# Residual decoder layer on 8 cores: the down projection in two token parts with weights cast in DRAM, and earlier issue of transposes and transfers

## The edit

- A1: the transposes of block b+1 go between the k/v product of block b and the next product, and the u products of the first half run four blocks behind.
- A2: one product is placed between the first scores. The GpSimd queue casts w_down from fp32 to bf16 into a DRAM tensor (wdb) in 32 pieces of 256 rows, 18 in A2 and 14 in B1.
- A3: the load of mixT for tile i+2 is issued when tile i's last product is done, ahead of that tile's stores; the first five loads of up weights are issued during the last tile.
- B2: all 2048 output columns at once, for tokens of blocks 0 to 7 and then for blocks 8 to 16. Weights come as bf16 from wdb on the SyncE queue, 4 MB each, 16 loads; activations are loaded 40 times instead of 80. f0d and its stores and fetches are gone; x1b has two buffers instead of three, un three instead of four.

```diff
...
+    Z = Place(nc, ring_at - 16 * NTOK * 2, end)
+    facc = Z("facc", [128, 9, D], F32)
+    Z.at = ring_at + 2 * 8192
+    un = Z("un", [128, 3, 8, 512], BF16)
+    x1b = Z("x1b", [128, 2, D], F32)
+    assert Z.at <= U.at
+    Z.at = U.at
+    wd = Z("wd", [128, 2, 8, D], BF16)
...
-    A1 = []
-    for b in range(6):
-        A1 += [("T", b), ("kv", b)]
-    for b in range(6):
-        A1 += [("u", 0, b)]
-    for b in range(6, NB):
-        A1 += [("T", b), ("kv", b), ("u", 0, b)]
+    A1 = [("T", 0)]
     for b in range(NB):
-        A1 += [("u", 1, b)]
+        A1.append(("kv", b))
+        if b + 1 < NB:
+            A1.append(("T", b + 1))
+        if b >= 4:
+            A1.append(("u", 0, b - 4))
+    A1 += [("u", 0, b) for b in range(NB - 4, NB)] + [("u", 1, b) for b in range(NB)]
...
+    def cast_down(r):
+
+        rows = slice(256 * r, 256 * r + 256)
+        nc.gpsimd.dma_start(out=wdb[rows, :], in_=w_down[rows, :]).then_inc(*M.up("wdb", r, 16))
...
+            if n >= 6:
+                cast_down(n - 6)
...
         pe.wait_ge(*M.at("maskb", 0))
         gemm("q", 0)
+        scores(0, 0)
         gemm("q", 1)
-        scores(0, 0)
         scores(0, 1)
+        gemm("q", 2)
         trans(0, 0)
         for s in range(NS):
-            if s + 2 < NS:
+            if 0 < s < NS - 2:
                 gemm("q", s + 2)
...
+    def load_wu(n):
+        nc.gpsimd.dma_start(out=wu[:, n % NW], in_=w_up_v[:, :, n * 256:(n + 1) * 256]).then_inc(*M.up(f"wu{n % NW}", n, 16))
+
...
         for b0, nb in MT:
+            if b0 + nb == NB:
+
+                for n in range(NW):
+                    pool.wait_ge(*M.at("o_full", (NB - 1, n // 2) if n < 4 else (b0 - 1, 3)))
+                    load_wu(n)
             for b in range(b0, b0 + nb):
...
-        for b in range(NB):
-            sp.wait_ge(*M.at("res", b))
-            nc.sync.dma_start(out=x1d[blk(b), :], in_=xo[:, b % 2, :]).then_inc(*M.up(f"x1st{b % 2}", b, 16))
-            i = tile_of[b]
-            if b == MT[i][0] and i >= 1 and i + 1 < len(MT):
-                l0, ln = MT[i - 1]
-                sp.wait_ge(*M.at("o_full", (l0 + ln - 1, 3)))
-                load_mix(i + 1)
-            if b + 2 < NB:
-                load_x(b + 2)
+        for i, (b0, nb) in enumerate(MT):
+            if i + 2 < len(MT):
+                sp.wait_ge(*M.at("o_full", (b0 + nb - 1, 3)))
+                load_mix(i + 2)
+            for b in range(b0, b0 + nb):
+                sp.wait_ge(*M.at("res", b))
+                nc.sync.dma_start(out=x1d[blk(b), :], in_=xo[:, b % 2, :]).then_inc(*M.up(f"x1st{b % 2}", b, 16))
+            for b in range(b0, b0 + nb):
+                if b + 2 < NB:
+                    load_x(b + 2)
...
     def pool_b1():
-        for n in range(32):
-            if n < NW:
-
-                pool.wait_ge(*M.at("o_full", (NB - 1, n // 2 if n < 4 else 3)))
-            else:
-                pool.wait_ge(*M.at("wu_free", n - NW))
-            nc.gpsimd.dma_start(out=wu[:, n % NW], in_=w_up_v[:, :, n * 256:(n + 1) * 256]).then_inc(*M.up(f"wu{n % NW}", n, 16))
+        for n in range(NW, 32):
+            pool.wait_ge(*M.at("wu_free", n - NW))
+            load_wu(n)
+            if 8 <= n < 22:
+                cast_down(n + 10)
...
     UN = [(4 * j, 4) for j in range(4)] + [(16, 1)]
-    DOWN = [(n, j) for n in range(14) for j in range(5)] + [(14, 0)]
-    for _j in range(1, 5):
-        DOWN += [(14, _j), (15, _j - 1)]
-    DOWN += [(15, 4)]
+    DOWN = []
+    for part, tiles in enumerate(((0, 1), (2, 3, 4))):
+        DOWN += [(8 * part + kb, j) for kb in range(6) for j in tiles]
+        for j in tiles:
+            DOWN += [(8 * part + 6, j), (8 * part + 7, j)]
+    last_of = {n: i for i, (n, j) in enumerate(DOWN)}
+    fs = lambda b: b if b < 8 else b - 8
 
     def load_u(i):
         n, j = DOWN[i]
         kb = n % 8
         b0, nb = UN[j]
-        if i >= 4:
-            sp.wait_ge(*M.at("un_free", i - 4))
-        if n < 8:
-            for ff in range(8 * kb, 8 * kb + 8):
-                sp.wait_ge(*M.at(f"ust{ff % 4}", ff))
-        nc.sync.dma_start(out=un[:, i % 4, :, 0:nb * 128], in_=ud[8 * kb:8 * kb + 8, :, b0 * 128:(b0 + nb) * 128].rearrange("c p t -> p c t")).then_inc(*M.up(f"un{i % 4}", i, 16))
+        if i >= 3:
+            sp.wait_ge(*M.at("un_free", i - 3))
+        else:
+            sp.wait_ge(*M.at("wu_free", 27 + i))
+        for ff in range(8 * kb, 8 * kb + 8):
+            sp.wait_ge(*M.at(f"ust{ff % 4}", ff))
+        nc.sync.dma_start(out=un[:, i % 3, :, 0:nb * 128], in_=ud[8 * kb:8 * kb + 8, :, b0 * 128:(b0 + nb) * 128].rearrange("c p t -> p c t")).then_inc(*M.up(f"un{i % 3}", i, 16))
+
+    def load_wd(n):
+        if n >= 2:
+            sp.wait_ge(*M.at("wd_free", n - 2))
+        kb = n % 8
+        nc.sync.dma_start(out=wd[:, n % 2], in_=wdb_v[:, 8 * kb:8 * kb + 8, :]).then_inc(*M.up(f"wd{n % 2}", n, 16))
 
     def sp_b1():
         for ff in range(64):
             sp.wait_ge(*M.at("u_done", ff))
             nc.sync.dma_start(out=ud[ff], in_=ut[:, ff % 4, :]).then_inc(*M.up(f"ust{ff % 4}", ff, 16))
-            if 40 <= ff < 44:
-                load_u(ff - 40)
+            if ff == 50:
+                sp.wait_ge(*M.at("wdb", 31))
+                sp.wait_ge(*M.at("h2T", (NB - 1, 1)))
+                sp.wait_ge(*M.at("x1st0", NB - 1))
+                sp.wait_ge(*M.at("x1st1", NB - 2))
+                load_wd(0)
+                load_wd(1)
+            if ff in (58, 60, 62):
+                load_u((ff - 58) // 2)
 
 
...
-            sp.wait_ge(*M.at("y", b))
-            nc.sync.dma_start(out=yrows(b), in_=x1b[:, b % 3, :]).then_inc(*M.up(f"yst{b % 3}", b, 16))
+                sp.wait_ge(*M.at(f"yst{b % 2}", b - 2))
+            nc.sync.dma_start(out=x1b[:, b % 2, :], in_=x1d[blk(b), :]).then_inc(*M.up(f"x1b{b % 2}", b, 16))
...
+            if i + 3 < len(DOWN):
+                load_u(i + 3)
+            if i == last_of[n] and n + 2 < 16:
+                load_wd(n + 2)
+            if i == 2:
+                for f in range(60, 64):
+                    sp.wait_ge(*M.at(f"ust{f % 4}", f))
                 fetch(0)
                 fetch(1)
...
+            if n % 8 == 7:
                 for b in range(b0, b0 + nb):
-                    put_y(b)
-                    if b + 2 < NB:
-                        fetch(b + 2)
...
+                        if 8 <= b < 16:
+                            act.wait_ge(*M.at("y", b - 8))
+                        nc.scalar.activation(out=facc[:, fs(b), q * 512:(q + 1) * 512], in_=bank[m % 8][:], func=AF.Copy).then_inc(*M.up("d_copy", m))
...
+            dve.wait_ge(*M.at("gmlp", 0))
+            nc.vector.scalar_tensor_tensor(out=facc[:, fs(b), :], in0=facc[:, fs(b), :], scalar=stat[:, 2, b:b + 1], in1=gmlp[:], op0=ALU.mult, op1=ALU.mult).then_inc(*M.up("fg", b))
+            dve.wait_ge(*M.at(f"x1b{b % 2}", b))
+            dve.wait_ge(*M.at("fg", b))
+            nc.vector.tensor_tensor(out=x1b[:, b % 2, :], in0=facc[:, fs(b), :], in1=x1b[:, b % 2, :], op=ALU.add).then_inc(*M.up("y", b))
...
+                if kb == 7 and b not in (0, 1, 8, 9):
+                    finish(b - 2)
+            if n == 7 and b0 + nb == 8:
+                finish(6)
+                finish(7)
+        finish(NB - 2)
...
```

More of the change, by code:

```diff
@@ L176, in build_once @@
     wob = dt("wob", [D, D], "Internal", BF16)
+    wdb = dt("wdb", [D_FF, D], "Internal", BF16)
     x1d = dt("x1d", [NTOK, D], "Internal")
     ud = dt("ud", [64, 128, NTOK], "Internal", BF16)
-    f0d = dt("f0d", [NTOK, 1024], "Internal")
     w_in_v = w_in.rearrange("(kc p) n -> p kc n", p=128)
     w_up_v = w_up.rearrange("(kc p) n -> p kc n", p=128)
-    w_down_v = w_down.rearrange("(kc p) n -> p kc n", p=128)
+    wdb_v = wdb.rearrange("(kc p) n -> p kc n", p=128)
     base, end = 16512, nc.sbuf_usable_end
@@ L194, in build_once @@
     so = P("so", [128, 2, 4], F32)
+    wpool_at = P.at
     wpool_sb = P("wpool_sb", [128, 4, 2, 512], BF16)
@@ L258, in build_once @@
     rt = U("rt", [128, 3, 436], F32)
[L259 to L265, removed]
-    gmlp = Z("gmlp", [128, D], F32)
[L267 to L271, removed]
+    Z = Place(nc, ring_at - 16 * NTOK * 2, end)
+    facc = Z("facc", [128, 9, D], F32)
+    gmlp = Z("gmlp", [128, D], F32)
+    Z.at = ring_at + 2 * 8192
[4 more added lines that the diff above has]
+    wd = Z("wd", [128, 2, 8, D], BF16)
+    djunk = nc.alloc_sbuf_tensor_at("djunk", [128, 2, D], BF16, offset=wpool_at)
     bank = [nc.alloc_psum_tensor(f"bank{i}", [128, 512], F32) for i in range(8)]
@@ L368, in sp_a1 @@
                     load_x(b + 2)
-                if b > 6 and (b - 1) % 4 == 3:
-                    put_pooled(0, (b - 1) // 4)
             elif p[0] == "kv":
@@ L375, in sp_a1 @@
                 half = p[1]
-                if half == 0 and b == 5:
-                    put_pooled(0, 0)
+                if half == 0 and b > 0 and b % 4 == 0:
+                    put_pooled(0, b // 4 - 1)
```

(79 more changed lines are left out.)

## What the kernel has to compute

```python
def decoder_layer(x, attn_fn, u_hist, pos0, norm_attn_pre, norm_attn_post, w_in, w_pool,
                  pool_scale, w_out, norm_mlp_pre, norm_mlp_post, w_up, w_down):
    h = rmsnorm(x, norm_attn_pre)
    q, k, v, u, ga, gp = split_proj(h, w_in)          # 2048 -> 7680
    a, k_state, v_state = attn_fn(q, k, v)            # window 128, 32 heads on 4 kv heads, sinks
    p, u_state = pool_branch(u_hist, u, pos0, w_pool, pool_scale)
    mixed = jax.nn.sigmoid(ga) * a + jax.nn.sigmoid(gp) * p
    x = x + rmsnorm(jnp.einsum('btd,de->bte', mixed, w_out), norm_attn_post)
    h2 = rmsnorm(x, norm_mlp_pre)
    f = jnp.einsum('btf,fd->btd', jnp.square(jax.nn.relu(jnp.einsum('btd,df->btf', h2, w_up))), w_down)
    x = x + rmsnorm(f, norm_mlp_post)
    return x, k_state, v_state, u_state
```

## Where the time went without the edit

| what | us |
|---|---|
| median of 3 runs | 3699.53 |
| lowest, highest run | 3609.82, 3839.06 |
| the profiled execution's own time | 3597.31 |
| its span on the slowest core | 3596.3 |
| TensorE busy in it | 3304.6 (92%) |
| VectorE, ScalarE, GpSimd busy | 1506.9, 928.2, 190.8 |

### Profiler output for the unedited kernel

How to read it: one execution, slowest core, us unless ns; L and a number is a source line. 1 busy time by engine, 2 the same in 40 slices (tenths; PEclk the granted TensorE clock), 3 DMA queues, 4 the chain that set the end, 5 groups by cost and what they waited for, 6 DMA issues and landing times.

```text
span 3596.3 us, 51800 instructions; the slowest of 8 cores (3581.9 to 3596.3 us)
## 1 busy us (share of the span) xinstructions
PE 3304.6 (92%) x19364; PEld 1639.6 (46%) x19364; DVE 1506.9 (42%) x2566; ACT 928.2 (26%) x2179; POOL 190.8 (5%) x316
## 2 busy tenths in 40 slices
PE   5888999999999977777999999999999999999984
PEld 2444444444444443334555555555544444444431
DVE  3424677677676733442222222222124445133356
ACT  2213555555555522221111111111210002200011
POOL 1000000000000001110000000000000000000011
PEclk9999999999999998888999999999999999999997
DMA  9338325324241153348433333535134355544579
GB/s 193 101 74 136 51 40 68 63 45 68 44 61 22 58 185 117 117 136 109 76 73 73 73 73 73 120 73 96 52 97 123 103 128 169 151 116 105 159 228 295
DMA packets 321906, 372.71 MB, mean 104 GB/s; under 512 B 54686, under 2 KB 279454, under 8 KB 310188
## 3 DMA queue, kind: packets, MB, share of 16 engines
q0 software_dynamic: 165440, 112.66, 22.9%
q1 hardware_dynamic: 156220, 256.73, 22.4%
HBM read 387.32 MB, written 107.47 MB: 138 GB/s over the span
## 4 chain that ended last, share of the span: by engine, by line
PE 83%; DMA 5%; DVE 5%; ACT 2%; issue 2%; SPq 1%; POOL 0%; DVEq 0%; ACTq 0%; POOLq 0%
PE bank L1144 26%; PE bank L1270 24%; PE bank L667 17%; PE bank L1047 6%; PE bank L445 5%; DMA f0b<-f0d 2%; PE bank L711 2%; DMA mixT<-mixd 1%; ACT Sm L805 1%; PE bank L743 1%; PE bank L688 1%; DVE nm L890 1%; DVE Sm L887 1%; DMA wa<-w_in 1%; DVE Pn L902 1%
## 5 line engine op out<-in xcount | busy, mean ns | idle before, releaser
L1270 PE MATMUL bank<-wd,un 128*128 128x512 bf16 x4352 | 944.5, 380 | 28.0 <-DVE facc L1320 26.9
L1144 PE MATMUL bank<-hT,wu 128*128 128x436 bf16 (+1 forms) x5120 | 943.6, 348 | 26.5 <-DMA wu<-w_up 26.5
L667 PE MATMUL bank<-hT,ring 128*128 128x512 bf16 (+1 forms) x3840 | 752.8, 351 | 3.0 <-DVE tb L913 1.6
L1144 PEld LDWEIGHTS bank<-hT,wu 128*128 128x128 bf16 x5120 | 501.0, 98 | 468.5 <-issue 29.4
L1270 PEld LDWEIGHTS bank<-wd,un 128*128 128x128 bf16 x4352 | 426.5, 98 | 545.9 <-issue 36.2
L1320 DVE TENSOR_TENSOR facc<-bank,facc 128x512 f32<-128x512 f32 x476 | 324.5, 690 | 520.2 <-PE bank L1270 520.2
L1174 DVE TENSOR_TENSOR ut<-rt 128x436 bf16<-128x436 f32 (+1 forms) x320 | 195.7, 612 | 764.2 <-ACT rt L1157 764.2
L667 PEld LDWEIGHTS bank<-hT,ring 128*128 128x128 bf16 x3840 | 336.7, 99 | 336.3 <-issue 18.3
L1157 ACT ACTIVATE rt<-bank 128x436 f32<-128x436 f32 (+1 forms) x320 | 170.6, 533 | 793.4 <-PE bank L1144 793.4
L805 ACT ACTIVATE Sm<-Sm,nm 128x257 f32<-128x257 f32 x544 | 270.1, 498 | 309.4 <-DVE nm L890 309.4
L1047 PE MATMUL bank<-wo,mixT 128*128 128x512 bf16 x1088 | 252.9, 395 | 72.2 <-DMA mixT<-mixd 70.1
(11 more groups left out here) (105 smaller groups left out, 1591.3 us busy)
## 6 DMA issues: line engine op xcount, KB each, us to landing
un<-ud SPq DMA_DIRECT2D x64, 1024.0 KB, 6.2
ud<-ut SPq DMA_DIRECT2D x64, 544.0 KB, 3.0
wu<-w_up POOLq DMA_DIRECT2D x32, 1024.0 KB, 11.4
wd<-w_down POOLq DMA_DIRECT2D x16, 2048.0 KB, 15.9
ring<-w_in POOLq DMA_DIRECT2D x24, 1024.0 KB, 12.5
x1d<-xo SPq DMA_DIRECT2D x17, 1024.0 KB, 5.1
x1b<-x1d SPq DMA_DIRECT2D x17, 1024.0 KB, 10.3
xin<-xp SPq DMA_DIRECT2D x16, 1024.0 KB, 7.3
```

The costliest lines, as they stand in the source:

```text
L667: ins = nc.tensor.matmul(out, lhsT=ring[:, slot(n), k, cl * 128:(cl + 1) * 128], rhs=hT[:, k, tok], start=(k == 0), stop=(k == 15))
L1144: ins = nc.tensor.matmul(bank[n % 6][:, 0:w], lhsT=wu[:, fp % NW, k, f * 128:(f + 1) * 128], rhs=hT[:, k, t0:t0 + w], start=(k == 0), stop ...
L1270: ins = nc.tensor.matmul(bank[m % 8][:], lhsT=un[:, i % 4, k, (b - b0) * 128:(b - b0 + 1) * 128], rhs=wd[:, n % 2, k, q * 512:(q + 1) * 51 ...
```

## A guess before measuring

TensorE, busy in 92% of the span, was taken to set the pace. Gains of 119 us less 10 for B2 gave 109, a span near 3485; the forecast said 3505 us, range 3445 to 3610, since the median after may lie above its span.

## Timing with the edit

The edit saved 4.5% of the run time.

| what | before | after |
|---|---|---|
| median, us | 3654.68 (4 runs, 3603.32 to 3839.06) | 3442.05 (4 runs, 3437.51 to 3445.43) |
| profiled execution: own time, span | 3597.31, 3596.3 | 3440.31, 3439.2 |
| TensorE busy | 3304.6 (92%) | 3274.3 (95%) |

The kernel is faster: 0.9548 of the time before, 95% interval 0.9534 to 0.9561. Some executions of this and of other kernels here ran well above the others of the same kernel; every ratio leaves them out, a median does not. The stages are compared in the two traces, whose spans differ by 157.1 us.

The account below looks back on a forecast made before the run.

Parts of the forecast that it names:

- TensorE sets the pace and only its idle time and slow products can be won: Whole kernel: TensorE is busy in 92% of the span, no product is removed, so only idle time and slow products can shrink.
- Out projection, 57 us of waits plus 15 of clock: A3: of 70.1 us mixT waits all but the first, 12.8, go; products at 217 instead of 232 ns return about 15.
- Up weights, 22 us: Before the up projection: the 26.5 us wait for up weights shrinks to about 4, as 21 us of products remain at issue.
- First stage, 20 us: A1: 16 waits on hT sum to 35.7 us; early ones are already hidden behind the u weights' load, so 20 count.
- Start of attention, 5 us: A2: its new start gives about 5 us.
- Down projection, 10 us longer: B2: some 35 us come back, but slower weight loads and y's pace make the stage about 10 us longer.
- waits on VectorE and the crowded end, 35 us back: B2: the 26.9 us wait on facc and the crowded end (DMA share 0.94) give back some 35 us.
- the eighth and sixteenth weight load: B2: these 4 MB loads, 25 or 41 us each, have a step of only 28 us; 5 us lost at each.
- the load at the change of token parts: B2: it stands in the SyncE queue behind y stores of tile 0, which wait on x1b fetches through two buffers; 25 us lost.
- the pace at which y fetches x1b: B2: y's pace of one fetch per block costs 10 us.
- The casts cost nothing: A2 and B1: casts writing 32 MB fall where DMA share is 0.36 and 0.43, and should cost nothing.
- The way to slower: B2: if a step's 6 MB took 80 us instead of 55, 14 steps lose 350 us: about 3835; slower overall given 0.03.

## Afterwards

### Why the prediction was right in its direction and too low in its gain

The kernel became 157 us faster (span 3596.3 to 3439.2), and the main cause is the out projection stage: 105.9 of the 157.1 us. It was not short of DMA bandwidth: its DMA engines were busy for 0.39 of the time over six tiles, and for 0.59 over the tiles of the changed kernel. Its SyncE queue issued the load of each tile's inputs behind the store of the residual, at the tile's end, and TensorE stood still at the start of seven tiles, 12.77 us at one and 9.34 to 10.27 at the others. With that order alone changed in the old kernel, the waits on these loads fell from 70.1 to 1.7 us, the same products took 239.3 us instead of 252.9, the stage fell by 80.1 us, and the kernel took 0.977 of its time. The other 26 us of the stage are the wait for the first up weights, 30.2 us in that kernel and 4.0 in the changed one, where they are loaded during the last tile. That part is read from the two traces; no kernel had this change alone.

Point by point:

- **TensorE sets the pace and only its idle time and slow products can be won.** Right. The up projection, where it was busy all the time, took 946.1 and 946.9 us, and the sum of what its waits and products lost gives each stage's gain within 4 us.
- **Out projection, 57 us of waits plus 15 of clock.** The mechanism was right, the first term too small. The prediction took the longest wait, 12.8 us, for that on a load which is not moved, the second tile's. The timeline of TensorE shows it at 1333.53, at the start of the third tile, whose load is moved. 66.7 of the 70.1 us went (68.4 with the order of these loads alone changed). The list of waits gives a longest wait, not its place; that has to be looked up. The clock's part, 15 us forecast, was 15.1 (252.9 to 237.8), and the granted clock over the tiles rose from 0.88 to 1.00.
- **Up weights, 22 us.** Right: the wait of 26.5 became one of 4.0 on VectorE. The first load went out at 1465.41, 24 us before the first up product, where before it was 17 (1619.31 and 1636.36).
- **First stage, 20 us.** This step failed; 37 were saved (35.7 by the median of the cores). It said that the early waits for the transposed inputs are hidden behind a load of weights. No such wait is in the trace: the first u product of the old kernel began at 74.56 us right behind the product before. All waits counted, 12 of 16 went, 26.9 us (35.7 to 8.8), the first four stayed, as the new order has its first u product only behind the k and v of the fifth block, and the products took 8.6 us less (196.2 to 187.6). With the old order put back into the changed kernel the waits were 35.7 us again and the span 35 us longer. The mistake came from the chain of work listed by its longest pieces, where shorter pieces are left out and look like a gap.
- **Start of attention, 5 us.** Not shown: 4.2 on the slowest cores, and 0.8 longer by the median of the eight.
- **Down projection, 10 us longer.** This step failed; it became 10.8 us shorter (15.6 by the median of the cores). The terms: waits on VectorE and the crowded end, 35 us back, were sized too high: 24.3 us of waits on VectorE came back and 5.3 us of tail behind the last products (42.8 to 37.5). On the other side 45 us were booked (5 each for the eighth and sixteenth weight load, 25 for the load at the change of token parts, 10 for the pace at which y fetches x1b) and one wait of 20.7 came (17.5 to 22.9 on the eight cores). The 4 MB loads landed in a median of 17.4 us; the prediction scaled the 1 MB loads of another tensor to 25 or 41 us. So the eighth and sixteenth load cost no wait. The pace of y's fetches was real: behind the last product VectorE waits three times for x1b, 11.7 us in all, as each fetch stands behind the store that frees its buffer. That sits inside the 37.5 us of tail, so the 29.6 us that came back are what is left after it. The term for the change of parts was right in kind and near in size: 25 forecast, 20.7 measured. It comes from the load's place in the queue behind two stores of y, each of which waits for VectorE and so for a fetch; with the load put ahead of them it was gone and the stage was 18 us shorter.
- **The casts cost nothing.** Right, for TensorE: with the casts and the new down projection taken out, the attention and up stages took 975.6 and 945.9 us against 973.4 and 946.9. They may slow other transfers: the up weights landed in a median of 13.4, 18.6 and 25.4 us in the three kernels with the casts, and in 11.4, 12.8 and 12.9 in the three without. The up projection took 946 to 947 us in all six.
- **The way to slower: a step's weights and activations take 80 us where its products take 55, and 350 us are lost.** It did not come: 17.4 us for 4 MB beside a step of 55.
- **The sum.** 109 us forecast, 157.1 measured. Of the 48 us missing, 17 are the first stage, 21 the down projection and 12 the out stage, less some 2 elsewhere. The median, 3442.05, lies 63 us under the forecast of 3505 and 3 under the low end of its range. 20 us of that distance were an allowance for the spread of the times before; the runs after lie within 8 us of each other.

A rule of the Trainium skill bears on the main cause: "DMA: Bandwidth & Descriptors", section Rules for kernel authors, says to issue a DMA early, compute, and wait on its semaphore late. This case agrees: with only the queue's order in the out projection of the old kernel changed, so that its inputs are issued earlier, 68.4 us of waits went, while the transfer's own time stayed nearly the same (7.7 and 7.2 us).

### What to carry to other kernels

On a queue that issues loads and stores in order, look at what each load stands behind: a store that waits for the end of a pipeline holds up a load whose buffer has long been free. It was so twice here, for the inputs of the out projection (80 us) and for the ninth weight piece (18 us), and both were mended by order alone. Idle gaps of TensorE are worth more than their length where the granted clock falls behind them; add the product time of the stage to the waits. And when a prediction leaves out a wait, find its time in the timeline first.

### What the hardware showed

- Transfers of 4 MB with rows of 4 KB landed in a median of 17.4 us, about 241 GB/s, in the same stage where 1 MB with rows of 1 KB took 6.3 us, about 166 GB/s (size over time from issue to landing). I had not expected so large a difference; which of size and row length makes it was not tried.
- TensorE's granted clock was 1.00 over the 945 us of the up projection, the full level of 2.4 GHz, with all eight cores at the same work. It was 0.88 over six tiles of the old kernel's out projection with a gap of 9.3 to 10.3 us behind each, and the first products behind such a gap ran at the lower level (1.2 GHz): behind the gap that ended at 1414.58 us the granted clock was 0.51 up to 1418.5 and 1.00 from there to 1427, and the 48 products took 12.41 us where 48 with no gap ahead took 10.52 in the changed kernel. The Trainium skill, "TensorE: Matmul & The Clock Gate", section "Wait — 56ns, not 53.3ns?", states 215.7 ns for back-to-back matmuls of 512 columns at full clock. The trace agrees: 942.6 us over the 4352 products of the changed down projection is 216.6 ns.
